# Attention's hand-overs in a new order: value products behind the next turn, output halves copied ahead of exponentials, branch C without full waits

## What was changed

Four things, all in attention:

1. TensorE issues turn(u) ahead of the value products of the head that ended with unit u-1.
2. ScalarE's step copies the output half of unit u-2 ahead of exps(u+2).
3. A second output tile, OSB, takes the pairs of the heads 0 and 1 in A and C; the copy then waits for the store before last there.
4. In C, VectorE's unit is cut into `biased`, `top` and `top_or_sink`, with a semaphore of VectorE's own in place of each drain; the biasing of unit u+2 stands between the row sum (with the sink) and the reciprocal of u, and low(u-1) between the reciprocal and the maximum.

No instruction that computes is added or removed. The lines' numbers below are those of the kernel before and after.

```diff
--- before.py
+++ after.py
@@ -337,7 +337,7 @@
         junk = take("junk", [P, QR + KVR])
         take("before_VL2", [P, 5 * NTOK - 4 * NTOK - QR - KVR + NTOK])
         VL2 = take("VL2", [P, NT, 2 * HD], F32R)
-        take("before_K2", [P, NTOK])
+        OSB = take("OSB", [P, NTOK])
         K2 = take("K2", [P, 2, NTOK], F32R)
         take = arena()
         take("before_VLB", [P, 4, NT, 256])
@@ -429,6 +429,9 @@
         bp_ev = sig("bp_ev", 24)
         sc_mm = sig("sc_mm", 168)
         sc_max = sig("sc_max", 168)
+        c_bias = sig("c_bias", 48)
+        c_top = sig("c_top", 48)
+        c_sum = sig("c_sum", 48)
         p_exp = sig("p_exp", 168)
         p_rec = sig("p_rec", 168)
         p_norm = sig("p_norm", 168)
@@ -520,7 +523,12 @@
 
             t0, nt = SEQS[s]
             r, c = slice(h % 2 * HD, (h % 2 + 1) * HD), slice(t0 * P, (t0 + nt) * P)
-            return oT[r, 12 + h // 2, c] if br.name == "X" else OS[r, c]
+            if br.name == "X":
+                return oT[r, 12 + h // 2, c]
+            return (OSB if br.name in "AC" and h < 2 else OS)[r, c]
+
+        def o_bank(h, s, rows):
+            return bank[5][rows, 0:SEQS[s][1] * P]
 
         def v_parts(br):
             return {"B": VLB, "X": VLX}[br.name] if br.name in "BX" else VL2
@@ -565,7 +573,7 @@
             def store_pair(l, n):
 
                 sp.wait_ge(o_ev.sem, o_ev.at(l, 4 * n + 3))
-                sp.dma_start(o_rows[n * P:(n + 1) * P, :], OS[:]).then_inc(o_out.sem, 16)
+                sp.dma_start(o_rows[n * P:(n + 1) * P, :], (OSB if n in (0, 2, 8, 10) else OS)[:]).then_inc(o_out.sem, 16)
 
             def store_gate(l, g, i):
                 row, t0, n = GPARTS[i]
@@ -938,8 +946,9 @@
                 act.wait_ge(pv_mm.sem, pv_mm.at(l, br.hs0 + it * (2 * br.heads) + br.hs(u)))
                 if br.name != "X":
 
-                    act.wait_ge(o_out.sem, o_out.at(l, it * (br.heads // 2) + (br.pair0 + h // 2) - 1))
-                act.activation(o_of(br, h, s), bank[5][HD:P, 0:SEQS[s][1] * P], ACT.Copy).then_inc(o_half.sem, 1)
+                    n = it * (br.heads // 2) + br.pair0 + h // 2
+                    act.wait_ge(o_out.sem, o_out.at(l, n - (1 if br.name == "B" else 2)))
+                act.activation(o_of(br, h, s), o_bank(h, s, slice(HD, P)), ACT.Copy).then_inc(o_half.sem, 1)
 
             def v_high(l, br, it):
                 act.activation(v_parts(br)[:][..., 0:HD], v_raw(br, it), ACT.Copy).then_inc(v_hi.sem, 1)
@@ -973,10 +982,10 @@
                 exps(0)
                 exps(1)
                 for u, (h, s, t, last) in enumerate(br.units):
+                    if u >= 2 and br.units[u - 2][3]:
+                        out_half(l, br, it, u - 2)
                     if u + 2 < nu:
                         exps(u + 2)
-                    if u >= 2 and br.units[u - 2][3]:
-                        out_half(l, br, it, u - 2)
                     act.wait_ge(p_turn.sem, p_turn.at(l, u0 + u))
                     t0, _ = SEQS[s]
                     if t == t0:
@@ -1389,25 +1398,33 @@
                     dve.tensor_scalar(it_nsink[:], it_sink[:], -1.0, None, ALU.mult)
                     dve.drain()
 
-                def maxima(u):
+                def biased(u):
+
                     h, s, t, last = br.units[u]
                     k0, n = br.window(u)
                     n *= P
-                    m = slice(u % 4, u % 4 + 1)
                     dve.wait_ge(sc_mm.sem, sc_mm.at(l, u0 + u))
-                    if br.name == "C":
-
-                        dve.wait_ge(p_turn.sem, p_turn.at(l, u0 + u - 3))
-                        o = (3 - (t - SEQS[s][0]) + k0) * P
-                        dve.scalar_tensor_tensor(out=PR[:, u % 3, 0:n], in0=ndist[:, o:o + n], scalar=it_slope[:, h:h + 1],
-                                                 in1=score_banks[u % 3][:, 0:n], op0=ALU.mult, op1=ALU.add)
-                        dve.drain()
-                        dve.tensor_reduce(nraw[:, m], PR[:, u % 3, 0:n], AX.X, ALU.max, negate=True)
-                        dve.drain()
-                        dve.tensor_tensor(nmax[:, m], nraw[:, m], it_nsink[:, h:h + 1], ALU.min).then_inc(sc_max.sem, 1)
-                    else:
-                        dve.tensor_reduce(nmax[:, m], score_banks[u % 3][:, 0:n], AX.X, ALU.max, negate=True)\
-                           .then_inc(sc_max.sem, 1)
+
+                    dve.wait_ge(p_turn.sem, p_turn.at(l, u0 + u - 3))
+                    o = (3 - (t - SEQS[s][0]) + k0) * P
+                    dve.scalar_tensor_tensor(out=PR[:, u % 3, 0:n], in0=ndist[:, o:o + n], scalar=it_slope[:, h:h + 1],
+                                             in1=score_banks[u % 3][:, 0:n], op0=ALU.mult, op1=ALU.add).then_inc(c_bias.sem, 1)
+
+                def top(u):
+                    n = br.window(u)[1] * P
+                    dve.wait_ge(c_bias.sem, c_bias.at(l, it * nu + u))
+                    dve.tensor_reduce(nraw[:, u % 4:u % 4 + 1], PR[:, u % 3, 0:n], AX.X, ALU.max, negate=True).then_inc(c_top.sem, 1)
+
+                def top_or_sink(u):
+                    h, m = br.units[u][0], slice(u % 4, u % 4 + 1)
+                    dve.wait_ge(c_top.sem, c_top.at(l, it * nu + u))
+                    dve.tensor_tensor(nmax[:, m], nraw[:, m], it_nsink[:, h:h + 1], ALU.min).then_inc(sc_max.sem, 1)
+
+                def maxima(u):
+                    n = br.window(u)[1] * P
+                    dve.wait_ge(sc_mm.sem, sc_mm.at(l, u0 + u))
+                    dve.tensor_reduce(nmax[:, u % 4:u % 4 + 1], score_banks[u % 3][:, 0:n], AX.X, ALU.max, negate=True)\
+                       .then_inc(sc_max.sem, 1)
 
                 def outputs(u):
 
@@ -1415,7 +1432,7 @@
                     n = it * (br.heads // 2) + (br.pair0 + h // 2)
                     dve.wait_ge(o_half.sem, o_half.at(l, br.hs0 + it * (2 * br.heads) + br.hs(u)))
                     out = o_of(br, h, s)
-                    dve.tensor_tensor(out, bank[5][0:HD, 0:SEQS[s][1] * P], out, ALU.add).then_inc(o_ev.sem, 1)
+                    dve.tensor_tensor(out, o_bank(h, s, slice(0, HD)), out, ALU.add).then_inc(o_ev.sem, 1)
 
                 def low(u):
 
@@ -1429,7 +1446,12 @@
 
                 ahead = 2
                 for u in range(ahead):
-                    maxima(u)
+                    if br.name == "C":
+                        biased(u)
+                        top(u)
+                        top_or_sink(u)
+                    else:
+                        maxima(u)
                 dve.wait_ge(v_hi.sem, v_hi.at(l, v_index(br, it)))
                 vp = v_parts(br)
                 dve.tensor_tensor(vp[:][..., HD:2 * HD], v_raw(br, it), vp[:][..., 0:HD], ALU.subtract).then_inc(v_lo.sem, 1)
@@ -1438,13 +1460,18 @@
                     dve.wait_ge(p_exp.sem, p_exp.at(l, u0 + u))
                     m = slice(u % 4, u % 4 + 1)
                     if br.name == "C":
-                        dve.tensor_tensor(psums[:, m], psums[:, m], esink[:, m], ALU.add)
-                        dve.drain()
+                        dve.tensor_tensor(psums[:, m], psums[:, m], esink[:, m], ALU.add).then_inc(c_sum.sem, 1)
+                        if u + ahead < nu:
+                            biased(u + ahead)
+                        dve.wait_ge(c_sum.sem, c_sum.at(l, it * nu + u))
                     dve.reciprocal(prec[:, m], psums[:, m]).then_inc(p_rec.sem, 1)
-                    if u + ahead < nu:
+                    if u + ahead < nu and br.name != "C":
                         maxima(u + ahead)
                     if u:
                         low(u - 1)
+                    if u + ahead < nu and br.name == "C":
+                        top(u + ahead)
+                        top_or_sink(u + ahead)
                     if br.name == "A" and it == 1 and 12 <= u < 12 + NT:
                         bc_norm(l, u - 12)
                     if br.name == "A" and it == 0 and u == 4:
@@ -1775,13 +1802,14 @@
                     pe.wait_ge(o_ev.sem, o_ev.at(l, n - 1))
                     nq = SEQS[s][1] * P
                     nk = br.nkt(s)
+                    out = o_bank(h, s, slice(0, P))
                     for k in range(nk):
                         q0, q1 = 0, nq
                         if br.name == "C" and nk == 4:
                             q0, q1 = ((0, 4), (0, 3), (1, 4), (2, 4))[k]
                             q0, q1 = q0 * P, q1 * P
-                        pe.matmul(bank[5][:, q0:q1], v_of(br, h, s, k), PH[:, k, q0:q1], start=k == 0, stop=False)
-                        ins = pe.matmul(bank[5][:, q0:q1], v_of(br, h, s, k), PL[:, k, q0:q1], start=False, stop=k == nk - 1)
+                        pe.matmul(out[:, q0:q1], v_of(br, h, s, k), PH[:, k, q0:q1], start=k == 0, stop=False)
+                        ins = pe.matmul(out[:, q0:q1], v_of(br, h, s, k), PL[:, k, q0:q1], start=False, stop=k == nk - 1)
                     ins.then_inc(pv_mm.sem, 1)
 
                 for u in range(2):
```

(2 more changed lines are left out.)

## The computation

```
h = rms_norm(x, norm1_g);  z = h @ w_in                       # 1024 x 6560
oa = softmax(q k^T / 8) v          # A: 8 heads of 64, 2 key heads, axial rotation
ob = softmax(q k^T / sqrt(96)) v   # B: 8 heads of 96 (64 + 32 rotated), low-rank q and kv
oc = window attention, |distance| <= 128, scores minus slope * distance,
     softmax over the scores and one sink value per head       # C: 8 heads of 64, 2 key heads
ox = softmax(q km^T / 8) vm        # X: 4 heads over 256 memory rows
merged = sum over the branches of sigmoid(gate_b) * (o_b @ w_branch_b)
x = x + merged @ w_out
x = x + expert_choice_moe(rms_norm(x, norm2_g))   # 16 experts, 32 and 64 tokens each
```

## Baseline

| | |
|---|---|
| median of 3 runs | 3521.34 us (3520.16 to 3522.02) |
| profiled execution | 3516.29 us |
| its span | 3514.6 us |
| granted TensorE clock, mean | 0.974 |
| TensorE (PE) busy | 3165.9 us, 90% |
| VectorE (DVE) busy | 2113.6 us, 60% |
| ScalarE (ACT) busy | 1892.1 us, 54% |
| GpSimd (POOL) busy | 378.7 us, 11% |
| attention, first layer | about 200 to 912 us of the span |

### Profiler output for the unedited kernel

The page is one execution under the profiler, slowest core; times in us unless marked ns, Lnnn a source line. Parts: engine busy times, 40 slices in busy tenths (PEclk is TensorE's granted clock), DMA queues, the critical chain, the costliest instruction groups (busy, mean ns, idle before and its releaser), DMA issues.

```text
span 3514.6 us, 46741 instructions
## 1 busy us (share of the span) xinstructions
PE 3165.9 (90%) x16388; PEld 2403.9 (68%) x16388; DVE 2113.6 (60%) x3010; ACT 1892.1 (54%) x3013; POOL 378.7 (11%) x476
## 2 busy tenths in 40 slices
PE   3998999889999699999959889997899996999997
PEld 3976777677555477777659778776775554777765
DVE  3465445665342688888834554556643427888885
ACT  3356555555312477777642665555552135777775
POOL 0011000111000021111000110011110001111110
PEclk9999999999999899999979999999999998999999
DMA  5111121113623699999842112111226228999997
GB/s 196 56 43 56 61 63 38 46 61 114 222 100 114 223 360 375 370 376 370 322 161 63 52 52 63 44 41 53 73 97 242 101 100 285 375 370 376 370 375 272
DMA packets 340510, 626.44 MB, mean 178 GB/s; under 512 B 16768, under 2 KB 102784, under 8 KB 340256
## 3 DMA queue, kind: packets, MB, share of 16 engines
q1 hardware_dynamic: 332880, 595.19, 47.4%
q0 software_dynamic: 7472, 29.17, 3.3%
HBM read 564.54 MB, written 66.06 MB: 179 GB/s over the span
## 4 chain that ended last, share of the span: by engine, by line
PE 68%; DVE 10%; ACT 6%; SPq 6%; DMA 4%; issue 3%; DVEq 2%; POOL 1%; ACTq 0%; POOLq 0%
PE bank L1673 11%; PE bank L1675 11%; PE bank L1674 11%; PE bank L1908 8%; PE bank L1733 7%; SPq L715 5%; PE bank L1921 5%; PE bank L1765 2%; PE bank L1757 2%; PE bank L1783 2%; PE bank L1784 2%; DMA mraw<-in_w_down_dram 1%; PE bank L1865 1%; PE bank L1867 1%; DVE nmax L1409 1%
## 5 line engine op out<-in xcount | busy, mean ns | idle before, releaser
L1208 DVE TENSOR_TENSOR mlo<-mraw,whi 128x2048 fp32r<-128x2048 f32 x192 | 439.6, 2290 | 97.8 <-ACT whi L852 97.8
L1208 DVE TENSOR_TENSOR mlo<-mraw,wlo 128x2048 fp32r<-128x2048 f32 x192 | 439.4, 2289 | 49.4 <-ACT wlo L852 47.8
L1674 PE MATMUL bank<-mlo,xsT_hi 128*96 128x512 f32 x1024 | 402.9, 393 | 0.0
L852 ACT ACTIVATE wlo<-mraw 128x2048 fp32r<-128x2048 f32 x192 | 367.3, 1913 | 58.9 <-PE bank L1675 37.0
L852 ACT ACTIVATE whi<-mraw 128x2048 fp32r<-128x2048 f32 x192 | 366.9, 1912 | 51.8 <-PE bank L1675 33.8
L1733 PE MATMUL bank<-hT_lo,whi 128*128 128x512 f32 (+1 forms) x1024 | 381.2, 372 | 0.0
L1733 PE MATMUL bank<-hT_hi,whi 128*128 128x512 f32 (+1 forms) x1024 | 359.0, 351 | 13.2 <-ACT fgs L847 13.2
L768 POOL TENSOR_SCALAR PR<-PR,prec 128x256 f32<-128x256 f32 (+2 forms) x336 | 192.1, 573 | 1578.3 <-DVE prec L1443 1578.3
L1733 PE MATMUL bank<-hT_hi,wlo 128*128 128x512 f32 (+1 forms) x1024 | 351.2, 343 | 0.0
L1673 PE MATMUL bank<-whi,hT_hi 128*128 128x256 f32 (+1 forms) x1088 | 312.0, 287 | 6.8 <-issue 6.8
L1674 PE MATMUL bank<-wlo,hT_hi 128*128 128x256 f32 (+1 forms) x1088 | 309.4, 284 | 0.0
(11 more groups left out here) (245 smaller groups left out, 6585.9 us busy)
## 6 DMA issues: line engine op xcount, KB each, us to landing
mraw<-in_w_gate_up_dram SPq DMA_DIRECT2D x256, 1024.0 KB, 14.2
mraw<-in_w_down_dram SPq DMA_DIRECT2D x128, 1024.0 KB, 15.9
wraw<-in_w_in_dram SPq DMA_DIRECT2D x50, 1024.0 KB, 5.8
G<-g_cols SPq DMA_DIRECT2D x16, 1536.0 KB, 6.5
g_cols<-fgs SPq DMA_DIRECT2D x64, 256.0 KB, 2.0
wdir<-in_w_branch_dram SPq DMA_DIRECT2D x8, 1792.0 KB, 11.5
o_rows<-OS SPq DMA_DIRECT2D x24, 384.0 KB, 2.7
oT<-o_rows SPq DMA_DIRECT2D x2, 4608.0 KB, 14.8
```

What stands on the lines that cost most here:

```text
L852: act.activation(m_hi(pos), m_raw(pos), ACT.Copy).then_inc(hi_made.sem, 1)
L1208: dve.tensor_tensor(m_lo(pos), m_raw(pos), m_hi(pos), ALU.subtract)\
L1674: pe.matmul(out, lhs_hi, rhs_lo, start=False, stop=False)
```

## Forecast, written ahead of the run

TensorE is 90% busy; its winnable pauses stand behind VectorE waiting for ScalarE's output-half copy. Per layer 15.5 (A, B) and 4.6 (C), twice, plus 4.6 clock make 45 us: profiled 3471, median 3476, range 3450 to 3510.

## Timing with the edit

The edit saved 1.6% of the run time.

The changed kernel takes 3463.3 us (median of 4 runs, 3457.0 to 3466.1) against 3520.75 of the kernel before beside it: ratio 0.9835, interval 0.9823 to 0.9847, 57 us less. The forecast was 3476, with 3450 to 3510 around it.

What follows compares the result with a forecast made beforehand.

Steps and rivals of the forecast that it cites:

- Second buffer: A and C, heads below 2: copies stop waiting for the last store, 2 x 1.26 = 2.5 us per layer.
- Half ahead of the exponential: ScalarE in A and B: six iteration ends 4.6 us, middle of A 1.7, square root 2.3, per layer.
- pipeline ends: A and B: some 13 pauses lost, each really 0.17 us longer than its row says, 2.2 us per layer.
- Turn ahead: Transposes fill pauses before value products: 4 x 0.4 us at B's squares, 3 x 0.2 in A, 2.2 per layer.
- the rival of the renamed pause: The turn waits for GpSimd as long as value products did: 12 us lost, 3488; counted within the forecast's 0.57.
- One sign named as wrong: Transposes waiting for GpSimd total more than 31 us in a layer.
- each B iteration by 1.3: Sign of being right: each iteration of branch B shrinks by 1.3 us.
- Clock: Half of the 1.2 GHz stretches go: about 3 us in the first layer, 1.6 in the second.
- C, 4.6: Branch C per layer: 3.0 for two long pauses, 5.6 for fourteen hand-overs, less 1.0 and 3.0, makes 4.6 us.
- counter-terms of the new order: Branch C per layer: later reciprocal at two first turns costs 1.0 us, later maximum at six bank waits 3.0.
- own-semaphore term at 0: Branch C: replacing full waits moves VectorE by -12 to +4 us per layer; TensorE sees little, taken as 0.
- The other rivals: No change, gain handed back waiting for branch weights: 3521, 0.07. Slower, reciprocal behind biased scores: 25 us per layer, 3540, 0.06.

Runs made afterwards that it cites:

- The half alone: Kernel before with output halves copied ahead of exponentials on ScalarE and one store buffer, nothing else: 3480.0 us, ratio 0.9887.
- the turn alone: Kernel before with only the turn issued ahead of the value products: 3517.3 us, ratio 0.9991.
- other kernels with the same B: Changed kernel with C's VectorE program as before (3464.9 us), with one store buffer (3469.2), or with full waits in C's new order (3482.5).
- with full waits: Changed kernel with C's new order kept but three full waits per turn in place of waits on VectorE's own semaphores: 3482.5 us, ratio 0.9895.
- the old order with the new waits: Changed kernel with B's square sum one turn later and C's old order, its three full waits replaced by own-semaphore waits: 3431.3 us, ratio 0.9735.
- the next two kernels: Changed kernel with B's square sum one turn later: 3435.9 us with C's new form, 3438.7 us with C's VectorE program as before.

## Looking back

### Why the prediction was right, and where its steps were not

The direction, the cause (VectorE waiting for the half) and the range held. The sum was 45 us. The medians differ by 57.5 and the spans by 50.3: of the two profiled executions that of before was a fast one of its kernel, that of after the slowest of four. Per layer the sum had 9.7 for A, 5.8 for B and 4.6 for C; the first layer gave 11.3, 0.1 and 13.4. That C's surplus made up for B is luck. By its terms:

- *Second buffer, 2.5 per layer:* right. Taking it away leaves some 2.3 of idle time per layer in A.
- *Half ahead of the exponential:* right in its places, and worth more than it was credited with, since what was credited to the turn in B, and most of what C gained, turned out to be its own. Of the six pauses at iteration ends five are gone; the sixth, B's last, was 0.91 and stayed, and no run here moved it. 1.33 became 0.36. 0.65 is gone, but the next transposes pause 1.90 instead of 1.43. The square root's 3.90 fell by 2.0 (2.3 was credited). A's idle time fell by 8.2 us in both layers, against 8.6 of terms (2.5, two ends of 0.76, 1.7, 2.3 and 0.6); the other 3.1 are busy time, for which half of the 2.2 of pipeline ends was credited and no clock. The half alone brought 41 us, and no cost of the moved copy shows.
- *Turn ahead, 2.2 in A and B:* over-sized and conditional. It is worth nothing alone, and 0.9 to 1.1 of idle time in A and B behind the earlier half (and 1.4 to 1.8 in C). The 0.4 credited at each of four squares in B came (1.87 to 1.40), but by the half: with the half alone it is 1.42, with the turn alone 1.83. There the turn did what the rival of the renamed pause says. One sign named as wrong did appear, transposes waiting over 31 us (32.5): the turn takes over pauses of the value products, whose wait fell by 21.3, so the sign was badly set.
- *B, "each B iteration by 1.3":* failed in length, 0.1 of the whole stage. The pauses gave 3.7 per layer, against 4.6 credited (four ends, four squares), and in this execution the clock took that back: pauses of 1.4 and 1.9 stayed at the squares, and stretches at 0.50 followed some of them. In other kernels with the same B it took less, 1.5 us of the stage being won in the mean.
- *Clock, 4.6 over both layers:* C's part came (5.3 and 1.9 less busy time), B's loss of 3.7 and 3.5 was not thought of. The step that failed is the assumption that low-clock stretches only go: in this execution B had more of them than before.
- *C, 4.6:* 13.4 and 11.9. Two steps failed, in opposite directions, and cancelled. The counter-terms of the new order (1.0 for first turns, 3.0 for bank waits) are real: with full waits they are 3.7 of turn waits and 3.8 of bank waits. In the changed kernel they don't show (bank waits 6.6 before, 6.0 after). The waits on own semaphores were set to 0 and are worth 5.3 where work stands between. What is left, 3.0 + 5.6 and the clock, is nearly the measured gain (8.1 and 10.0 of idle time, and the clock), and the half alone gives most of it. That the two errors cancel is luck.
- *The own-semaphore term at 0* was taken because TensorE sees little of VectorE. The runs give 0.16 per full wait with independent work between, and 10.6 us of C's stage in two layers. The bounds of -12 to +4 us per layer were summed wrongly as well: they count only what the new waits cost; with the 0.08 of each full wait that goes, the prediction's own rows give -23 to -7, and the timelines give some -16 (an estimate). The prediction named the Trainium skill, "VectorE: DVE Perf Modes", section "The DRAIN you can't avoid", as a rule by which the term is exactly 0; the runs go against that reading. The section also says that a next operation which is not held starts earlier, and the reciprocal that starts 0.08 ahead of its predecessor's end agrees.
- *The other rivals:* the wait for the branch weights stayed 6.7 us and moved along with attention, so nothing was handed back. The whole new order, with the reciprocal behind biased scores, costs 4.6 and 6.1 us of C's stage with full waits, not 25.

Still open is why a stretch at 0.50 follows one pause of a given length and not another like it, and so why the same waits in B leave 0.98 in one execution and 0.99 in another; no run told these apart.

### To carry to other kernels

Before a reordering is priced on the waiting engine, find the one wait behind which both kinds of pause stand, and order the engine that ends it: here one copy moved ahead of one exponential was 70% of the gain, and a second wait of the same kind (a square, in B) was worth another 27. Price a new order and its cheaper waits separately: here two terms of 5 us hid each other, and the old order with the new waits has the lowest median, though its interval overlaps those of the next two kernels. Where pauses shrink but stay, read busy time beside idle time, and in more than one execution: the clock can take back what the pauses give.

### What the hardware showed that was not expected

- Two independent VectorE instructions with no full wait between overlap by 0.08 us; a full wait between them opens a gap of 0.08 instead.
- A wait on the engine's own semaphore between dependent neighbours leaves 0.04, a full wait 0.08.
- B's busy time for the same 1477 products was 244.6 to 252.3 us in these kernels, at granted clocks of 1.00 to 0.98, and 247.6 to 252.3 where program and waits of B were the same too.
